# New pads around the weight buffers and six small changes in a two-block transformer kernel

### What is the reference?

```python
def hybrid_layer(x, layer_idx, norm_g, w_in, ...):
    h = rms_norm(x, norm_g)
    p = split_columns(jnp.einsum("bsd,de->bse", h, w_in))
    ...                                   # forgetting, differential, MoBA and gated linear attention
    mixed = jnp.concatenate([fox, diff, moba, gla], axis=-1)
    return x + jnp.einsum("bse,ed->bsd", mixed, w_out)

def forgetting_attention(q, k, v, log_f):  # within: logits get cum(query) - cum(key) added
    ...
        logits = jnp.einsum("bhqd,bhkd->bhqk", q_i, k, ...) * scale
        logits = logits + c_i[..., :, None] - cum[:, :, None, :]
```

### What does the change do?

The pads (in 4-byte numbers for each partition) ahead of `H`, behind it, ahead of `whi` and ahead of `z` are set anew: `H`, `raw` and `wlo` start 192 bytes lower than before, `whi` where it was, and `z` (with `G`) 320 bytes higher. A slab that streams both halves waits for `whi` before its first matmul and for `wlo` before its first low matmul. The first slab runs in groups of four chunks, starts after 8 instead of 12 chunks of `H`, and is preceded by 16 matmuls of ones into a PSUM tile that is written again later. The last slab of the program is no longer divided into groups of four. Three small products contract over 128 rows or are put in another order, so that the number of rows in use changes less often; for one of them the rest of `rstd` is cleared first. The wait ahead of the channel sums asks for the first of four normed heads instead of the fourth.

```diff
-    sb("ahead_of_H", [P, 48])
     H = sb("H", [P, DC, 2 * T], F32R)
-    sb("behind_H", [P, 80])
+    sb("ahead_of_raw", [P, 80])
...
     wlo = sb("wlo", [P, RAW, 2048], F32R)
+    sb("ahead_of_whi", [P, 48])
     whi = sb("whi", [P, RAW, 2048], F32R)
...
-    sb("ahead_of_z", [P, 24])
+    sb("ahead_of_z", [P, 104])
...
+                both = streams_both(key)
                 if not opening:
-                    pe.wait_ge(S("lo_ready"), n + 4 * i + 1)
+                    pe.wait_ge(S("hi_ready" if both else "lo_ready"), n + 4 * i + 1)
                 if r.value is not None and 4 * i + j >= r.value:
+                    if both:
+                        pe.wait_ge(S("lo_ready"), n + 4 * i + 1)
                     value_slab(r, 4 * i + j - r.value)
...
-                handed = key[0] in HANDED and isinstance(i, int) and 4 * i + j == r.count - 1
-                step = 1 if opening or not streams_both(key) else 4 if handed else r.kt
+                handed = key[0] in HANDED and isinstance(i, int) and 4 * i + j == r.count - 1 and r is not runs[-1]
+                step = 1 if not both else 4 if opening or handed else r.kt
...
                         if opening and at == 0:
-                            pe.wait_ge(S("h_ready"), 12)
+                            pe.wait_ge(S("h_ready"), 8)
...
+                    if both and not opening and first == 0:
+                        pe.wait_ge(S("lo_ready"), n + 4 * i + 1)
                     for at in chunks:
...
-                pe.matmul(pX[:, 4 * t:4 * t + 4], z[0:64, 6, tok], ones[0:64, 0:4], start=True, stop=False,
-                          skip_group_check=True)
+                pe.matmul(pX[:, 4 * t:4 * t + 4], z[:, 6, tok], C("halves", 0, 1).to_broadcast([P, 4]), start=True,
+                          stop=False, skip_group_check=True)
...
-            for a, b, q0, w in ((0, P, 0, P), (P, 3 * P, P, T)):
-                for m, (q, kk) in enumerate(pairs):
-                    last = pe.matmul(pS[:, a:b], q[:, q0:q0 + P], kk[:, 0:w], start=m == 0, stop=m == len(pairs) - 1)
+            for m, (q, kk) in enumerate(pairs):
+                for a, b, q0, w in ((0, P, 0, P), (P, 3 * P, P, T)):
+                    last = pe.matmul(pS[:, a:b], q[:, q0:q0 + P], kk[:, 0:w], start=m == 0 and a == 0,
+                                     stop=m == len(pairs) - 1, skip_group_check=True)
...
-                last = pe.matmul(pS[:, a:b], fox_cum[:, q0:q0 + P], fox_keys[:, h, 0:w], start=False, stop=True)
+                last = pe.matmul(pS[:, a:b], rstd[:, q0:q0 + P], z[:, h, 0:w], start=False, stop=True)
...
-                pe.wait_ge(S("o_normed"), 4 * l + 4)
+                pe.wait_ge(S("o_normed"), 4 * l + 1)
                 channel_sums(l)
...
         pe.wait_ge(S("pool_const"), 4)
+        pe.wait_ge(S("hi_part"), 1)
+        for _ in range(16):
+            pe.matmul(pX[:, 0:P], ones[:], ones[:], start=True, stop=True, skip_group_check=True)
...
             dve.wait_ge(S("level_ready"), 8 * (l + 1))
+            dve.memset(rstd[:, 0:T], 0.0)
             link(dve.memset(fox_cum[:, T:2 * T], 1.0))
```

More of the change, by code:

```diff
@@ L637, in run @@
                         w = slice(k * r.m, (k + 1) * r.m)
-                        if streams_both(key):
+                        if both:
                             pe.matmul(b[0:r.m, :], whi[:, n % RAW, w], r.src[:, k, :], start=at == 0, stop=False)
```

### Where does the old version spend its time?

One profiled execution on the slowest core, in us unless ns is written; L12 is line 12 of the kernel. 1 busy time (PEld: TensorE's weight loads), 2 busy tenths in 40 slices (PEclk: granted clock), 3 DMA queues, 4 the chain that ended last, 5 costly groups with the idle time before them and its releaser, 6 DMA issues. The chain is left out here.

```text
span 3371.7 us, 53679 instructions
## 1 busy us (share of the span) xinstructions
PE 3336.6 (99%) x20334; PEld 2895.6 (86%) x20334; DVE 2610.3 (77%) x3392; ACT 1529.8 (45%) x1642; POOL 863.3 (26%) x633
## 2 busy tenths in 40 slices
PE   8999999999999999999999999999999999999998
PEld 7988888888888889888888888888878888888887
DVE  7887788787786878877887787867867866677775
ACT  5654444343433556544443434335444444444443
POOL 0432333121122423414331121214432004150004
PEclk9999999999999999999999999999999999999999
DMA  6445555555555554445555555556544455544454
GB/s 230 157 152 181 190 189 187 176 201 177 205 174 189 200 179 165 148 170 190 192 187 177 198 179 201 176 188 202 188 163 150 163 175 189 180 163 150 163 186 151
DMA packets 90648, 605.21 MB, mean 179 GB/s; under 512 B 10192, under 2 KB 10353, under 8 KB 29297
## 3 DMA queue, kind: packets, MB, share of 16 engines
q1 hardware_dynamic: 89424, 599.83, 51.9%
q10 hardware_dynamic: 1056, 3.11, 0.3%
HBM read 600.80 MB, written 2.10 MB: 179 GB/s over the span
## 5 line engine op out<-in xcount | busy, mean ns | idle before, releaser
L639 PE MATMUL bank<-H,whi 128*128 128x512 f32 x6496 | 1606.2, 397 | 15.9 <-DVE H L1677 13.7
L1155 ACT ACTIVATE whi<-raw 128x2048 fp32r<-128x2048 f32 (+2 forms) x609 | 1093.6, 1796 | 1092.4 <-DMA raw<-in_slabs_down 263.0
L1621 DVE TENSOR_TENSOR wlo<-raw,whi 128x2048 fp32r<-128x2048 f32 (+2 forms) x609 | 1325.8, 2177 | 248.2 <-ACT whi L1155 240.6
L639 PEld LDWEIGHTS bank<-H,whi 128*128 128x128 f32 x6496 | 1186.9, 188 | 278.4 <-issue 21.3
L648 PEld LDWEIGHTS bank<-H,wlo 128*128 128x128 f32 x6624 | 833.1, 188 | 39.7
L648 PE MATMUL bank<-H,wlo 128*128 128x256 f32 x6624 | 852.3, 277 | 0.0
L511 POOL TENSOR_TENSOR sqtmp<-tmp 128x256 f32<-128x256 f32 x88 | 219.1, 2490 | 869.6 <-DVE tmp L2201 869.6
L639 PE MATMUL bank<-G,whi 128*128 128x512 f32 x1408 | 348.7, 394 | 0.0
L639 PEld LDWEIGHTS bank<-G,whi 128*128 128x128 f32 x1408 | 254.8, 188 | 52.2
L1555 ACT ACTIVATE G<-sqtmp 128x256 f32 (+1 forms) x88 | 36.8, 418 | 402.9 <-POOL sqtmp L511 402.9
L1642 DVE TENSOR_REDUCE tmp<-bank 128x256 f32<-128x512 f32 x216 | 149.0, 690 | 76.8 <-PE bank L648 76.0
(11 more groups left out here) (387 smaller groups left out, 2856.5 us busy)
## 6 DMA issues: line engine op xcount, KB each, us to landing
raw<-in_slabs_up SPq DMA_DIRECT2D x176, 1024.0 KB, 4.9
raw<-in_slabs_down SPq DMA_DIRECT2D x128, 704.0 KB, 4.0
raw<-in_slabs_wo SPq DMA_DIRECT2D x32, 1024.0 KB, 4.9
raw<-in_slabs_pg SPq DMA_DIRECT2D x32, 1024.0 KB, 4.9
raw<-in_slabs_gates SPq DMA_DIRECT2D x32, 1024.0 KB, 4.9
raw<-in_slabs_wout SPq DMA_DIRECT2D x32, 1024.0 KB, 4.9
raw<-in_slabs_sc SPq DMA_DIRECT2D x24, 1024.0 KB, 4.9
raw<-in_slabs_fox SPq DMA_DIRECT2D x24, 1024.0 KB, 4.9
```

Source lines behind the costliest of these rows:

```text
L639: pe.matmul(b[0:r.m, :], whi[:, n % RAW, w], r.src[:, k, :], start=at == 0, stop=False)
L1155: act.activation(whi[:, n % RAW, 0:w], raw[:, n % RAW, 0:w], ACT.Copy).then_inc(S("hi_ready"), 1)
L1621: dve.tensor_tensor(wlo[:, n % RAW, 0:w], raw[:, n % RAW, 0:w], whi[:, n % RAW, 0:w].bitcast(F32), ALU.subtract).then_inc(S("lo_ready"), 1)
```

### How fast was the old version?

| | |
|---|---|
| time, median of 3 runs | 3373.32 us (3372.41 to 3373.91) |
| the profiled execution | 3373.81 us, span 3371.7 us |
| TensorE matmul busy | 3336.6 us, 99% |
| VectorE busy | 2610.3 us, 77% |
| ScalarE busy | 1529.8 us, 45% |
| GpSimd busy | 863.3 us, 26% |
| mean granted TensorE clock | 0.998 |
| from HBM | 600.80 MB, 179 GB/s |

### What was expected?

The prediction took TensorE, busy 99% of the span with weight slabs, as the bound. Begin, waits and row changes sum to about 9 us, giving 3364 us; 4 us for the pads gives 3360, 8 times in 10 between 3328 and 3376.

### What happened to the run time?

Run time went down by 0.6%.

The changed kernel took 3352.67 us (median of 4 runs, 3349.71 to 3356.92) against 3372.95 us before (4 runs, 3372.41 to 3373.91): ratio 0.994, 95% interval 0.9928 to 0.9953, 20.3 us less. The profiled execution has a span of 3350.2 us against 3371.7 us.

A forecast was written before the change was run, and what follows sets the result against it.

The forecast's parts named there:

- the pads: New address distances of H and G to the high weights: open term, taken as half a nanosecond per high matmul, 4 us gained.
- the row changes: Small products on TensorE: some 50 fewer changes in the number of rows in use, worth 2 to 3 us.
- The begin: Opening of the kernel: second slab starts at about 17.4 instead of 21.61 us, 4.2 us saved and kept.
- The split wait on low weights and the looser wait ahead of the channel sums: TensorE's waits on low weights, 2.2 us, and on the last normed heads, 2.1 us, should mostly go: 3 us.
- the distance to the low weights stays as it was: Addresses of H and G: the pads leave their distance to the low weights unchanged; no size given.
- the undivided last slab: Last slab of the program, no longer in groups: claimed to be off the path, no gain counted.

### Why was the prediction right, and which of its terms were not?

The change made the kernel 20.3 us faster, from 3372.95 to 3352.67 us, and the main cause is the small things, not the pads: with the old pads put back and all else kept, the kernel took 3354.76 us, 19.3 us under the 3374.02 us of the kernel before, measured again beside it. Of the small things the row changes are the largest: with these alone put back it took 3363.42 us, 10.8 us more. The prediction named 3360 us, with a range from 3328 to 3376, and was right in direction and range; its terms did not fit equally well.

The begin was priced at 4.2 us, from the time at which the second slab's high weights are ready. That was right, and so was the way: the first slab's matmuls were to run at full pace from the start, and its first four pairs take 1.50 us where each of the first seven pairs took 0.64 us. The second slab starts at 17.11 instead of 21.61 us. (The parts of the new begin were not tried apart.) With the old pads the fifth slab starts at 35.92 instead of 40.05 us, 4.1 us kept; in the one profiled execution of the whole change it starts at 37.21 us, because a transfer of constants landed late and a bank came free 1.5 us later.

The split wait on low weights and the looser wait ahead of the channel sums were priced at 3 us out of 2.2 + 2.1 us of idle time. Both rows are gone from the list of waits, so about 4 us were to be had. No run took these waits alone; but 4.1 for the begin, 10.8 for the row changes and 4.3 for the waits are 19.2 us, and the run without the new pads measured 19.3. The runs of each of these changed kernels spread over 4 to 7 us, so that it closes this well is partly luck.

The row changes were the mis-sized term: 2 to 3 us for some 50 changes, measured 10.8 us, about 0.2 us for each. The step that failed is the price. It was taken as the difference of two busy times per matmul, 0.35 us over 8 rows against 0.28 us over 128 rows, and charged only to the narrow matmul. One such product is two records in the listing (the sixteen matmuls of ones ahead of the first slab stand there as 32), so the 16 records are eight products and the difference for one of them was twice what the prediction read. And the full-height matmul that follows a narrow one is stretched too, as is the way into the next weight matmul. Start to start, one head of the forgetting attention took 1.98 us and takes 1.12 us, with four row changes gone from it. The full-height product between two narrow ones stands in the listing of the kernel before with 5.6 us for 16, just as long as the narrow group's 5.6 us, and with 4.8 us in the changed one; the sum left it out.

By the same starts the 10.8 us are shared out: eight heads of the forgetting attention, 0.86 us each, 6.9 us; eight heads of the first block's attention, from 1.99 to 1.60 us by nothing but another order of the same products, 3.1 us; the key sums 0.9 us. For one change that is about 0.2 us in the two attentions and 0.1 us at the key sums.

The Trainium skill, TensorEngine Tiling (Array Packing), Key Properties, says that changing the tiling mode, not just the tile, drains TensorE. The traces agree with a cost at each change, if another number of rows in use counts as another mode: in a forgetting head the step is longer on the way down (0.31 against 0.22 us) and on the way back (0.62 against 0.24 us), and the 56 changes that went (four in each of 8 forgetting heads, two in each of 8 heads of the first block's attention, eight around the key sums) were worth 10.8 us. That it is a drain, no run here shows.

The pads were called open and given 4 us, a gain of half a nanosecond on the high matmuls. The net size was nearly met, by luck and for a wrong reason. The high matmuls did not gain half a nanosecond but about 4 on average, from 233 to 227 ns in the median start to start: 34 us less in the high groups once the high weights have the new distance from H and G, all else as with the old pads. The step that failed is the half sentence that the distance to the low weights stays as it was, taken to mean that the low matmuls stay as they were. On H they went from 113 to 118 ns, 26 us with those on G, and smaller groups of 256 columns lost some more. A slab went from 5.55 to 5.54 us. With the high weights and what lies behind them moved by 192 bytes, and H and the low weights at their old addresses, the kernel took 3352.04 us with the same groups to half a microsecond, so the loss on the low matmuls belongs to the same move that brought the gain. The kernel with the old pads took 3354.76 us; these runs overlap, 3351.59 to 3355.44 against 3349.77 to 3354.03 us, so the pads are worth 0 to 3 us and no more can be said.

The forecast that the undivided last slab brings nothing was not tried; in the trace of before its four groups take 1.38 to 1.39 us each, as a quarter of any slab does (5.55 us).

### What carries over to other kernels?

Price a narrow matmul between full ones by the starts of the whole sequence, up to the first matmul behind it, and not by the busy time of the narrow one: here the whole was 10.8 us, some four times the price of 2 to 3 us. Where the weights come in two halves, read both groups after a shift of addresses; the larger of the two movements, 34 us here, is not the gain. A wait for the last of several things that a stage needs can be cut at the point where its first half is enough. The row of the wait says beforehand what there is to be had at most; here 2.2 and 2.1 us went from the list, and the sum of the terms fits if all of it was gained.

### What was not expected of the hardware?

Moving the high weights, and what lies behind them, by 192 bytes changes the low weights' matmuls on H, which read neither that buffer nor anything that moved: 1.82 to 1.89 us for sixteen. With H, G and both halves of the weights at one residue modulo 512 bytes the sixteen take 1.91 us. Why is open. The high matmuls follow their own distance from the activations, 233 ns at 192 bytes and 227 ns at none, with either distance between the two weight buffers; for the low ones these two distances were not tried apart. One high and one low matmul together take 346, 345 and 347 ns in the three layouts, so that the split between them moves far more than the sum, and these runs cannot tell a real conflict on the low matmuls from a stretch that begins in the high ones and is only recorded later.

The Trainium skill, TensorE: Matmul & The Clock Gate, Wait — 56ns, not 53.3ns?, gives 512 columns / 2.4 GHz + about 2.5 ns, 215.7 ns, for back-to-back matmuls at the full clock. At a granted clock of 1.00 no layout of these runs reached that with these weights, where each matmul has its own weight load: 233 ns before, 227 ns after, in the median. The measurement decides, and the address distance is part of the difference.

In the two attentions a row change cost about 0.2 us, nearly as much as one 512-column matmul.
